# First loads, first splits, one wait and the order of some matmul chunks rearranged in a two-block kernel

**Trace summary.** How to read it: one execution, slowest core, us unless ns; L and a number is a source line. 1 busy time by engine, 2 the same in 40 slices (tenths; PEclk the granted TensorE clock), 3 DMA queues, 4 the chain that set the end, 5 groups by cost and what they waited for, 6 DMA issues and landing times.

```text
span 982.7 us, 21254 instructions
## 1 busy us (share of the span) xinstructions
PE 797.9 (81%) x8283; PEld 650.1 (66%) x8284; DVE 482.8 (49%) x794; ACT 355.7 (36%) x488; POOL 51.9 (5%) x145
## 2 busy tenths in 40 slices
PE   5998979699999999789999998786556565775554
PEld 5998769689999999778989864443333232443232
DVE  3564488668787855575787633232221221331222
ACT  5443187355464554363885231111110101110111
POOL 4000000000000000011040000000000000000000
PEclk8999999889999999898999999898897887998887
DMA  8575413259889845543428768999999999999993
GB/s 270 172 262 208 171 43 130 87 214 326 315 296 314 288 132 185 169 157 102 127 65 328 296 241 359 411 428 427 425 428 427 422 429 425 424 428 427 423 428 135
DMA packets 89013, 278.80 MB, mean 284 GB/s; under 512 B 8031, under 2 KB 67850, under 8 KB 71562
## 3 DMA queue, kind: packets, MB, share of 16 engines
q1 hardware_dynamic: 88270, 276.86, 72.7%
q10 hardware_dynamic: 700, 1.36, 0.4%
HBM read 277.15 MB, written 1.05 MB: 283 GB/s over the span
## 4 chain that ended last, share of the span: by engine, by line
PE 57%; DMA 26%; DVE 8%; ACT 4%; issue 2%; SPq 0%; DVEq 0%; ACTq 0%
DMA projR<-in_w_up 18%; PE bank L385 10%; PE bank L386 9%; PE bank L387 9%; PE bank L1970 8%; DMA Whi<-in_w_up 8%; PE bank L1991 2%; DVE Whi_r L323 2%; PE bank L1557 1%; PE acc L1663 1%; PE acc L1661 1%; PE acc L1658 1%; PE bank L1663 1%; PE bank L1661 1%; PE bank L1658 1%
## 5 line engine op out<-in xcount | busy, mean ns | idle before, releaser
L385 PE MATMUL bank<-R_r,Whi_r 128*128 128x256 f32 x800 | 234.9, 294 | 16.0 <-DVE R_r L2270 4.9
L386 PE MATMUL bank<-R_r,Whi_r 128*128 128x256 f32 x800 | 231.4, 289 | 0.0
L387 PE MATMUL bank<-R_r,Whi_r 128*128 128x256 f32 x720 | 207.3, 288 | 0.0
L385 PEld LDWEIGHTS bank<-R_r,Whi_r 128*128 128x128 f32 x800 | 158.7, 198 | 20.5 <-issue 14.3
L386 PEld LDWEIGHTS bank<-R_r,Whi_r 128*128 128x128 f32 x800 | 158.8, 198 | 0.1
L387 PEld LDWEIGHTS bank<-R_r,Whi_r 128*128 128x128 f32 x720 | 142.1, 197 | 0.0
L2778 DVE TENSOR_TENSOR V<-V,bank 64x256 f32<-64x256 f32 x34 | 14.4, 424 | 198.4 <-ACT V L1407 198.2
L1970 PE MATMUL bank<-Whi,S 128*32 128x256 f32 x832 | 62.6, 467 | 35.0 <-DMA Whi<-in_w_up 32.6
L1407 ACT ACTIVATE V<-bank 64x256 f32<-64x256 f32 x34 | 12.8, 375 | 212.1 <-PE bank L1970 212.1
L2215 DVE TENSOR_TENSOR Whi_r<-Wlo,Whi_r 128x2048 fp32r<-128x2048 f32 x33 | 75.6, 2290 | 24.8 <-ACT Whi_r L1190 11.7
L323 DVE TENSOR_TENSOR Whi_r<-Wlo,Whi_r 128x1024 fp32r<-128x1024 f32 x54 | 65.0, 1247 | 42.9 <-ACT Whi_r L314 42.8
(11 more groups left out here) (494 smaller groups left out, 1566.2 us busy)
## 6 DMA issues: line engine op xcount, KB each, us to landing
Wlo<-in_w_in SPq DMA_DIRECT2D x24, 1024.0 KB, 5.2
Wlo<-in_w_gate_up SPq DMA_DIRECT2D x22, 1024.0 KB, 5.1
Whi<-in_w_gate SPq DMA_DIRECT2D x10, 2048.0 KB, 30.3
Whi<-in_w_up SPq DMA_DIRECT2D x10, 2048.0 KB, 34.7
Whi<-in_w_down SPq DMA_DIRECT2D x10, 2048.0 KB, 35.6
Wlo<-in_w_gate SPq DMA_DIRECT2D x9, 2048.0 KB, 33.6
projR<-in_w_up SPq DMA_DIRECT2D x9, 2048.0 KB, 36.8
Wlo<-in_w_up SPq DMA_DIRECT2D x9, 2048.0 KB, 38.0
```

The lines of the kernel that those rows point to most:

```text
L385: pe.matmul(o, w_hi[:, c], tile(x_hi, k), start=(k == 0), stop=False)
L386: pe.matmul(o, w_hi[:, c], tile(x_lo, k), start=False, stop=False)
L387: mm = pe.matmul(o, w_lo[:, c], tile(x_hi, k), start=False, stop=(k == KT - 1))
```

**Timings so far.**

| what | us |
|---|---|
| time, median of 3 | 981.47 |
| the profiled execution's own time | 984.44 |
| its span | 982.7 |
| TensorE matmul busy | 797.9 (81%) |
| VectorE busy | 482.8 (49%) |
| ScalarE busy | 355.7 (36%) |
| mean granted TensorE clock | 0.928 |
| 16 transposes at line 1500, the first time (chain of waits: from 83.03, "x8") | 1.94 |
| the same, the second time (from 96.94, "x8") | 0.87 |

**Reference program.**

```python
# first block
u = rmsnorm(h, attn_pre_norm)
proj = u @ w_in                                   # 1024 x 3584
hq, hf, hi, hg, sq, sk, sv = split(proj)          # each 512 wide
o = [hgrn2_mix(hq, hf, hi) normed * silu(hg), stick_breaking_mix(sq, sk, sv) normed]
h = h + rmsnorm(concat(o) @ w_out, attn_post_norm)
gate, up = split(rmsnorm(h, ffn_pre_norm) @ w_gate_up)
h = h + rmsnorm((silu(gate) * up) @ w_down, ffn_post_norm)
h = h + (p @ ple_proj) * sigmoid(h @ ple_gate)
# second block
mod = silu(c) @ w_ada + b_ada
proj = (rms_norm(h, g_mix) * (1 + sc1) + sh1) @ w_in_2
...                                               # mixing, w_out_2, then 32 experts, top 2
```

**Modification.** The load of x goes to the head of the SyncE queue, ahead of the first two weight loads, and the gain that it displaces goes to ScalarE's queue; the other small vectors all go behind the weights. ScalarE and VectorE split four tiles of x, then half of the first weights, then the other four tiles and the other half, and the first chunk waits for each half and each tile in turn. A chunk given a `ready` function takes both column halves of a source tile before the next tile. The first transposes of v no longer wait on `vtok_ready`.

```diff
@@ pe_chunk
-            for t in range(2):
-                if between and t == 1:
-                    between()
+            def step(t, k, start):
+                ...
+            if ready:
                 for k in range(KT):
-                    if ready and t == 0:
-                        ready(k)
-                    ...
+                    ready(k)
+                    for t in range(2):
+                        mm = step(t, k, k == 0 and t == 0)
+            else:
+                for t in range(2):
+                    if between and t == 1:
+                        between()
+                    for k in range(KT):
+                        mm = step(t, k, k == 0)
             mm.then_inc(sem(name), 1)
@@ SyncE
-            sp.dma_start(vrow[0:KT, :], vector_rows("attn_pre_norm")).then_inc(sem("gain_in"), 16)
+            sp.dma_start(x_tok.rearrange("p (t n) -> p t n", t=TT),
+                         d["x"][0].rearrange("(t p) n -> p t n", p=P)).then_inc(sem("x_in"), 16)
             ...
             for j in range(2):
                 sp_load(sp, proj1, 0, j)
-            for name, n in VROWS[2::2]:
+            for name, n in VROWS[1:]:
                 sp.dma_start(vrow[VO[name]:VO[name] + n, :], vector_rows(name)
                              ).then_inc(sem("v_in"), 16)
+            sp.dma_start(brow[0:6 * KT, :], ...).then_inc(sem("v_in"), 16)
@@ ScalarE
-            act.dma_start(x_tok..., d["x"][0]...).then_inc(sem("x_in"), 16)
-            for name, n in VROWS[1::2]:
-                act.dma_start(vrow[...], vector_rows(name)).then_inc(sem("v_in"), 16)
-            act.dma_start(brow[0:6 * KT, :], ...).then_inc(sem("v_in"), 16)
+            act.dma_start(vrow[0:KT, :], vector_rows("attn_pre_norm")).then_inc(sem("gain_in"), 16)
             act.dma_start(p_tok..., d["p"][0, 0]...).then_inc(sem("p_in"), 16)
             ...
-            for k in range(KT):
-                act.wait_ge(*upto("xT_done", k // 2 + 1))
-                act.activation(tile(R24_r, k), ..., scale=v("attn_pre_norm", k)).then_inc(sem("x_hi"), 1)
-            act_first(act, proj1)
+            for g in range(2):
+                for k in range(4 * g, 4 * g + 4):
+                    act.wait_ge(*upto("xT_done", k // 2 + 1))
+                    act.activation(tile(R24_r, k), ..., scale=v("attn_pre_norm", k)).then_inc(sem("x_hi"), 1)
+                act.wait_ge(*upto("proj1_full0", 16))
+                act.activation(slot_r[proj1[4][0]][:, g * HALF:(g + 1) * HALF], ...
+                               ).then_inc(sem("proj1_hi0"), 1)
+            act_hi(act, proj1, 0, 1)
@@ TensorE
-            pe.wait_ge(*upto("x_lo", KT))
+            def proj1_first(k):
+                if k % 4 == 0:
+                    pe.wait_ge(*upto("proj1_lo0", k // 4 + 1))
+                pe.wait_ge(*upto("x_lo", k + 1))
+
             pe.wait_ge(*upto("ones_set"))
-            proj1_chunk(0, 0)
+            pe_chunk(pe, bank[0], proj1[4][0:2], SRC_LO, "proj1_done0", proj1_first)
             ...
             def v_transposes(n, first):
-                pe.wait_ge(*upto("vtok_ready", n * TT))
+                if n:
+                    pe.wait_ge(*upto("vtok_ready", n * TT))
@@ VectorE
-            for k in range(KT):
-                dve.wait_ge(*upto("x_hi", k // 2 * 2 + 2))
-                dve.scalar_tensor_tensor(out=tile(R24_r[:, KT * T:2 * KT * T], k), ...).then_inc(sem("x_lo"), 1)
-            dve_first(dve, proj1)
+            for g in range(2):
+                for k in range(4 * g, 4 * g + 4):
+                    dve.wait_ge(*upto("x_hi", k // 2 * 2 + 2))
+                    dve.scalar_tensor_tensor(out=tile(R24_r[:, KT * T:2 * KT * T], k), ...).then_inc(sem("x_lo"), 1)
+                c = slice(g * HALF, (g + 1) * HALF)
+                dve.wait_ge(*upto("proj1_hi0", g + 1))
+                dve.tensor_tensor(slot_r[proj1[4][1]][:, c], ..., ALU.subtract).then_inc(sem("proj1_lo0"), 1)
+            dve_lo(dve, proj1, 0, 1)
```

More of the change, by code:

```diff
@@ L376, in pe_chunk @@
             x_hi, x_lo = (R24_r[:, a:a + KT * T] for a in at)
-            for t in range(2):
-                if between and t == 1:
-                    between()
-                for k in range(KT):
-                    if ready and t == 0:
-                        ready(k)
[L383 to L387, removed]
+            def step(t, k, start):
+                c = slice(k * 256 + t * P, k * 256 + (t + 1) * P)
+                o = b[:, t * T:(t + 1) * T]
+                pe.matmul(o, w_hi[:, c], tile(x_hi, k), start=start, stop=False, skip_group_check=True)
+                pe.matmul(o, w_hi[:, c], tile(x_lo, k), start=False, stop=False, skip_group_check=True)
+                return pe.matmul(o, w_lo[:, c], tile(x_hi, k), start=False, stop=(k == KT - 1),
+                                 skip_group_check=True)
+            if ready:
+                for k in range(KT):
+                    ready(k)
[7 more added lines that the diff above has]
+                        mm = step(t, k, k == 0)
             mm.then_inc(sem(name), 1)
@@ L664, in _ @@
                 sp_load(sp, proj1, 0, j)
-            for name, n in VROWS[2::2]:
+            for name, n in VROWS[1:]:
                 sp.dma_start(vrow[VO[name]:VO[name] + n, :], vector_rows(name)
                              ).then_inc(sem("v_in"), 16)
+            sp.dma_start(brow[0:6 * KT, :], d["b_ada_2"].rearrange("a (k p) -> (a k) p", p=P)
+                         ).then_inc(sem("v_in"), 16)
             for i in range(1, IN1 // 512):
@@ L1003, in _ @@
             signal_free(act, "act")
-            act.dma_start(x_tok.rearrange("p (t n) -> p t n", t=TT),
-                          d["x"][0].rearrange("(t p) n -> p t n", p=P)).then_inc(sem("x_in"), 16)
-            for name, n in VROWS[1::2]:
[L1007 to L1010, removed]
+            act.dma_start(vrow[0:KT, :], vector_rows("attn_pre_norm")).then_inc(sem("gain_in"), 16)
             act.dma_start(p_tok[:, :].rearrange("p (t n) -> p t n", t=TT),
@@ L1017, in _ @@
             act.wait_ge(*upto("gain_ready"))
-            for k in range(KT):
-                act.wait_ge(*upto("xT_done", k // 2 + 1))
-                act.activation(tile(R24_r, k), bank[XT_BANKS[k // 2]][:, (k % 2) * T:(k % 2 + 1) * T],
-                               ACT.Copy, scale=v("attn_pre_norm", k)).then_inc(sem("x_hi"), 1)
-            act_first(act, proj1)
+            for g in range(2):
+                for k in range(4 * g, 4 * g + 4):
+                    act.wait_ge(*upto("xT_done", k // 2 + 1))
+                    act.activation(tile(R24_r, k), bank[XT_BANKS[k // 2]][:, (k % 2) * T:(k % 2 + 1) * T],
+                                   ACT.Copy, scale=v("attn_pre_norm", k)).then_inc(sem("x_hi"), 1)
+                act.wait_ge(*upto("proj1_full0", 16))
+                act.activation(slot_r[proj1[4][0]][:, g * HALF:(g + 1) * HALF],
+                               slot[proj1[3][0]][:, g * HALF:(g + 1) * HALF], ACT.Copy
+                               ).then_inc(sem("proj1_hi0"), 1)
+            act_hi(act, proj1, 0, 1)
             for b in range(4):
@@ L2020, in _ @@
             dve.wait_ge(*upto("gain_ready"))
-            for k in range(KT):
-                dve.wait_ge(*upto("x_hi", k // 2 * 2 + 2))
[L2024 to L2028, removed]
-            dve_first(dve, proj1)
+            for g in range(2):
+                for k in range(4 * g, 4 * g + 4):
+                    dve.wait_ge(*upto("x_hi", k // 2 * 2 + 2))
+                    dve.scalar_tensor_tensor(
+                        out=tile(R24_r[:, KT * T:2 * KT * T], k),
+                        in0=bank[XT_BANKS[k // 2]][:, (k % 2) * T:(k % 2 + 1) * T],
+                        scalar=v("attn_pre_norm", k), in1=tile(R24_r, k).bitcast(F32),
+                        op0=ALU.mult, op1=ALU.subtract).then_inc(sem("x_lo"), 1)
+                c = slice(g * HALF, (g + 1) * HALF)
+                dve.wait_ge(*upto("proj1_hi0", g + 1))
+                dve.tensor_tensor(slot_r[proj1[4][1]][:, c], slot[proj1[3][0]][:, c],
+                                  slot_r[proj1[4][0]][:, c].bitcast(F32), ALU.subtract
+                                  ).then_inc(sem("proj1_lo0"), 1)
+            dve_lo(dve, proj1, 0, 1)
             g = VO["hg_lower_gamma"]
```

**Effect.** The kernel now needs 1.3% less time.

| what | before | after |
|---|---|---|
| time, median of 4 runs each | 981.48 us (981.26 to 981.75) | 969.48 us (965.5 to 971.74) |
| ratio | | 0.9869, 95% interval 0.9847 to 0.9892 |
| span of the profiled execution | 982.7 us | 963.8 us (its own time 965.5) |
| mean granted TensorE clock | 0.928 | 0.935 |
| TensorE matmul busy | 797.9 us | 791.7 us |

The trace after belongs to the fastest of its four runs, and the trace before to a run of 984.44 us, so the two traces differ by 18.9 us; a stage must be weighed by the runs and not by this pair alone.

The account below looks back on a forecast made before the run. TensorE was taken to set the pace where the change acts, the DMA-bound expert stage beginning only after the dense stages. Head 4.0, dropped wait 4.3 and chunks with second projection 2.7 sum to 11.0 us, so 970.5 us, range 967 to 974.5.

Parts of the forecast that it names:

- chunks that await sources: First chunks awaiting their sources: filling waits of 1.2 and 1.2 us with the second column half saves 2.4 us together.
- the head: Kernel start up to the first projection matmul: x about 1.2 us earlier, splits off the path 2.8 us; 4.0 us.
- the dropped wait: First transposes of v: 3.1 us pause for a gate sigmoid goes, 1.2 us of slow clock comes back; together 4.3 us.
- the second projection's share: Projection of the second block: about 0.3 us saved, added to the 2.4 us of the chunks that await sources.
- The term put at about nothing: Clock in the chunks that await sources: cold matmuls leave little more to win there; no size given.
- The first weights: At the head: they follow x at about 8.3 us, in time for ScalarE.
- The prediction's way to no gain: Over roughly 500 us TensorE-bound, some 2% less clock costs 10 us, about 981; chances 0.04 within 0.2%, 0.02 slower.

**Why the time came out within the range while the sum behind it was partly wrong.**

**The main cause.** The change took waits of TensorE out of the dense part, and with them part of the time that TensorE ran at the slow clock; nothing behind the dense part took this back. Everything ahead of the first expert matmul, in the windows view (start and end us, length; busy us of TensorE matmuls with their count, of weight loads, VectorE, ScalarE and GpSimd; granted clock; DMA share; GB/s), before and in the two traces of the whole change:

```profile
0.00:575.38 575.38, 531.90 (x4391) 505.98 (x4393) 379.96 (x517) 303.51 (x370) 34.37 (x79) 0.96 0.59 206
```

```profile
0.00:558.20 558.20, 524.66 (x4391) 499.62 (x4393) 379.79 (x517) 303.06 (x370) 35.29 (x79) 0.98 0.61 212
0.00:562.49 562.49, 528.70 (x4391) 504.21 (x4393) 379.90 (x517) 303.00 (x370) 35.38 (x79) 0.97 0.61 210
```

TensorE's idle time, length less busy time, fell from 43.5 to 33.5 and 33.8 us, and the same 4391 matmuls took 7.2 and 3.2 us less. The idle time is steady; what the clock gives varies from trace to trace. The parts, each run alone, are worth 6.7 us (the order of the column halves in chunks that await sources, ratio 0.9932), 4.2 us (the head, 0.9957) and 2.8 us (the dropped wait, 0.9971). That is 13.7 us, beside 12.9 (10.6 to 15.0) and 16.5 us (12.1 to 20.9) for the whole in two blocks of runs. The largest part is the order of the halves.

**The step that failed** is the one on the chunks that await sources. The prediction counted only the short waits between sources, 2.7 us with the second projection's share, and said that the slow matmuls there "leave little more to win". Run alone, this order gained 6.7 us (3.4 to 9.9), and the whole change without it gained 7.3 us (4.9 to 9.6) where the whole gained 12.9 and 16.5. The waits were sized rightly: inside the three chunks the idle time fell by 2.5 us, the average of three traces with the new order against four with the old. The term put at about nothing was the clock: TensorE's busy time for the same matmuls fell by another 4.4 us in these chunks, which took 21.9 to 24.4 us instead of 27.5 to 31.0. At the first gate they had run slowly because TensorE kept pausing: the slow time there was 13.7 us in each of the four traces with the old order, and 10.2, 10.2 and 6.8 us with the new one; and with the old order kept and 42 useless matmuls in the short waits it was 6.8 us. That last is one trace, and it saved no time (0.9997 of before), as the useless matmuls used up what the clock gave back. At the other two chunks the slow times of old and new order overlap, so there the part of the pauses is not shown.

**The head** was forecast at 4.0 us and measured 4.2 (1.7 to 6.8) alone, but the traces show less of it at the place itself. The first weights were put at 8.3 us and came at 9.73, which held the first split for 0.90 us, and x came 0.93 and not 1.2 us earlier. So the first matmul came 2.9 us earlier and not 4.0. In the four traces with the new head it starts at 12.1 to 12.6 us, against 14.9 to 15.3, and the first chunk ends 3.1 us earlier on average. That the timed gain is as large as the forecast is within its interval, and no trace shows where a further microsecond would come from.

**The dropped wait** was forecast at 4.3 us: 3.1 of idle time and 1.2 of clock. Both show in the trace of this edit alone, in which TensorE is busy without a break, the clock stays at 1.00 instead of 0.87 and 0.95, the eight transposes behind the wait take 0.87 us instead of 1.94 (eight each time, sixteen in all), and the stretch from the first chunk's end to the second transposes is 4.7 us shorter. All four traces without the wait are shorter there than all four with it, by 4.7 us or more. The timed gain was 2.8 us (1.1 to 4.5). The trace before comes from a run some 3 us over its median, and a comparison of whole lengths with that one trace overstates a gain; why the time shows less than the stretch is open.

**The forecast total**, 11.0 us, came near in part by luck: 2.7 for the order was 4 us too little, and against it the wait's 4.3 was 1.5 too much by its time, or the head's 4.0 about one too much by the traces. The whole gained more than forecast, 12.0 and 14.8 us by the medians of the two blocks.

**The rivals.** The prediction's way to no gain, that fewer pauses would lower the granted clock, did not come about: the mean clock of a run was 0.933 to 0.935 with the change, by the medians of its two sets of runs, and 0.927 to 0.929 before. After the result a second one stood: the trace showed 17.2 us won at the first expert matmul and the median only 12.0, as if the DMA-bound expert stage had given 5 us back. It fell. In eight traces the time from the first expert matmul to the end is 405.6 to 407.6 us, with and without the change, and a second trace of the whole change reached that matmul 12.9 us earlier than before instead of 17.2. What varies from run to run is how much of the dense part is granted the slow clock: 20.5 us ahead of the first expert matmul in the first of these two traces, 34.1 in the second.

The Trainium skill, page "TensorE: Matmul & The Clock Gate", section "What's actually happening", has a TensorE that has idled at 1.2 GHz and one kept busy at 2.4 GHz, and calls the number of slow matmuls at a kernel's start run-variable: "the same kernel measures 6, 11, or 14". The traces agree in kind, here in mid-kernel as well: at three places the same kernel ran at a mean clock of 0.83 in one trace and 0.66 to 0.67 in the other.

**What to carry to other kernels.**

When a matrix engine consumes a source as it arrives, give it all the work that each tile allows before it asks for the next one, even if the sum of the waits looks small: here the waits were worth 2.5 us and TensorE's faster matmuls 4.4. Before counting a shorter wait as a gain, look whether the engine only came later to it. Look in a shared semaphore for waits on steps that the consumer does not read. Before weighing a gain of one per cent, look at where the clock is low in more than one trace of the same kernel, and compare medians, not a single pair of traces.

**What the runs showed of the hardware.**

Useless matmuls can be free: 42 of them in short pauses left the time at 0.9997 of before (0.9977 to 1.0016), with 17.1 instead of 27.3 us of slow time around the three chunks. A pause of 3.1 us in the midst of dense matmuls had 3.4 to 6.8 us of slow clock around it in four traces of four, and the four traces without the pause had none there. The spread between runs of one kernel is large beside the parts of this change: over 21 and 17 runs the kernel before took 978.49 to 988.08 us, while its first four runs lay within 0.5 us and made the spread look small.
